# Two attentions: one mask product per head instead of two, and more of the turned copies on ScalarE

### What does this kernel compute?

```python
# A: each query keeps the n_top best admissible keys of an indexer (gathered)
logits = jnp.einsum('bqhd,bqkd->bhqk', qb, kg) * (A_HEAD_DIM ** -0.5) + bias
logits = jnp.where(valid[:, None], logits, NEG)
p = jax.nn.softmax(logits, axis=-1)
out = jnp.einsum('bhqk,bqkd->bqhd', p, vg)         # then out @ w_o
...
# B: a query sees the keys of its own chunk of 64 and of earlier ones
mask = key_chunk[None, :] <= (t // CHUNK)[:, None]
logits = jnp.einsum('bqhd,bshd->bhqs', qb, k) * (QK_DIM ** -0.5)
logits = jnp.where(mask, logits, NEG)
p = jax.nn.softmax(logits, axis=-1)
out = jnp.einsum('bhqs,bshd->bqhd', p, v)          # then out @ w_o
```

### What was edited?

In A the logits of both blocks of a pair of heads come first, and then one mask product of 384 columns a head, where there were one of 128 and one of 256. In B the two mask products of 128 columns of a head become one of 256, through a view of two stretches of the bank. The turned copies of heads 1, 4, 7, 10 and 13 are made by ScalarE in both attentions; before, ScalarE made none in A and those of heads 1 and 10 in B, and VectorE the others. In A such a copy stands behind the exponentials two heads later, in B ahead of them. The weight copies stay where they were.

```diff
-        pick_mask = sb("pick_mask", [P, NB, SEQ], BF16)
+        pick_mask = sb("pick_mask", [P, 384], BF16)
...
+        act_turns = {"A": (1, 4, 7, 10, 13), "B": (1, 4, 7, 10, 13)}
...
                         nc.tensor.matmul(psum[:, logit_bank[h % 4], c0:c0 + w],
                                          A["qT"][r0:r0 + 64, i, blk * P:blk * P + P],
-                                         A["kT"][r0:r0 + 64, 0:w], start=True, stop=False)
-                    for h in pair:
-                        ins = nc.tensor.matmul(psum[:, logit_bank[h % 4], c0:c0 + w], ident_bf[:, :],
-                                               pick_mask[:, blk, 0:w], start=False, stop=True)
-                        if blk == NB - 1:
-                            close_bank(ins, f"A.h{h}.S")
+                                         A["kT"][r0:r0 + 64, 0:w], start=blk == 0, stop=False, skip_group_check=True)
+                for h in pair:
+                    ins = nc.tensor.matmul(psum[:, logit_bank[h % 4], 0:384], ident_bf[:, :], pick_mask[:, :],
+                                           start=False, stop=True, skip_group_check=True)
+                    close_bank(ins, f"A.h{h}.S")
...
-                                     B["kT"][:, h, 0:w], start=True, stop=False, skip_group_check=True)
-                    ins = nc.tensor.matmul(out[:, c0 + w - P:c0 + w], ident_bf[:, :], chunk_mask[:, :],
-                                           start=False, stop=True, skip_group_check=True)
+                                     B["kT"][:, h, 0:w], start=blk == 0, stop=False, skip_group_check=True)
+                ins = nc.tensor.matmul(out[:, 0:512].rearrange("p (a b) -> p a b", b=256)[:, :, 0:128], ident_bf[:, :],
+                                       chunk_mask[:, :].unsqueeze(1).to_broadcast([P, 2, P]), start=False, stop=True,
+                                       skip_group_check=True)
...
+            def turned(L, h):
+                S = A if L == "A" else B
+                act.wait_ge(*full[f"{L}.h{h}.T"])
+                run(S["PT"][:, h % 2, :], psum[:, bank[f"{L}.h{h}.T"], 0:384], ACT.Copy, read[f"{L}.h{h}.T"])
...
+                    if L == "A" and h - 2 in act_turns["A"]:
+                        turned("A", h - 2)
...
-                if h in (3, 12):
-                    turned_b(h - 2)
+                if h - 2 in act_turns["B"]:
+                    turned("B", h - 2)
...
+                    if L == "A" and h - 1 in act_turns[L]:
+                        dve.wait_ge(*full[f"A.h{h - 1}.T"])
                     if h < 13:
                         row_min(h + 3)
...
-                    if L == "A" or h not in (0, 1, 10):
+                    if h not in act_turns[L] and (L == "A" or h):
                         turned(L, h)
```

More of the change, by code:

```diff
@@ L1978, in key_mask @@
                 act.wait_ge(*done[f"A.sel{blk}"])
-                run(pick_mask[:, blk, 0:w], A["score"][:, blk, 0:w], ACT.Relu, done[f"A.mask{blk}"], bias=far)
+                run(pick_mask[:, 128 * blk:128 * blk + w], A["score"][:, blk, 0:w], ACT.Relu, done[f"A.mask{blk}"], bias=far)
             def query_half(j):
@@ L2159, in _ @@
                 keys_turned(u)
-            def turned_b(h):
-                act.wait_ge(*full[f"B.h{h}.T"])
-                run(B["PT"][:, h % 2, :], psum[:, bank[f"B.h{h}.T"], 0:384], ACT.Copy, read[f"B.h{h}.T"])
             def between_b(h):
```

### Where does the old version spend its time?

The page is one execution under the profiler, slowest core; times in us unless marked ns, Lnnn a source line. Parts: engine busy times, 40 slices in busy tenths (PEclk is TensorE's granted clock), DMA queues, the critical chain, the costliest instruction groups (busy, mean ns, idle before and its releaser), DMA issues.

```text
span 1108.2 us, 17854 instructions
## 1 busy us (share of the span) xinstructions
PE 1096.9 (99%) x7009; PEld 978.5 (88%) x7009; DVE 760.1 (69%) x1059; ACT 606.5 (55%) x788; POOL 139.4 (13%) x103
## 2 busy tenths in 40 slices
PE   8999999999999999999999999999999999999997
PEld 8868888888998888888889999898899989999996
DVE  5864665656668566656557978576688577988884
ACT  6584544444699654444455546555555357546453
POOL 3633100000273530000030000000000002000003
PEclk9999999999999999999999999999999999999999
DMA  9835565556521356655555654446653566555631
GB/s 298 292 117 106 180 209 193 188 194 225 176 82 45 115 182 196 188 194 188 196 178 164 217 158 130 151 155 213 209 160 127 164 216 228 201 177 192 226 134 39
DMA packets 138929, 194.00 MB, mean 175 GB/s; under 512 B 7163, under 2 KB 113112, under 8 KB 138860
## 3 DMA queue, kind: packets, MB, share of 16 engines
q1 hardware_dynamic: 129004, 184.02, 50.4%
q10 hardware_dynamic: 9248, 8.95, 3.1%
q0 software_dynamic: 608, 0.08, 0.1%
HBM read 191.90 MB, written 6.37 MB: 179 GB/s over the span
## 4 chain that ended last, share of the span: by engine, by line
PE 93%; ACT 4%; DVE 2%; issue 1%; ACTq 0%; DVEq 0%
PE psum L624 22%; PE psum L625 22%; PE psum L626 22%; PE psum L838 11%; PE psum L842 6%; ACT arena L1745 3%; PE psum L712 2%; PE psum L742 1%; PE psum L1388 1%; PE psum L1415 1%; PE psum L1240 1%; PE psum L901 1%; PE psum L902 1%; DVE arena L2698 1%; PE psum L900 1%
## 5 line engine op out<-in xcount | busy, mean ns | idle before, releaser
L2404 DVE TENSOR_TENSOR wlo<-raw,whi 128x2048 fp32r<-128x2048 f32 (+1 forms) x134 | 302.3, 2263 | 136.0 <-ACT whi L1759 134.9
L1759 ACT ACTIVATE whi<-raw 128x2048 fp32r<-128x2048 f32 (+1 forms) x152 | 283.1, 1872 | 174.2 <-PE psum L626 126.0
L624 PE MATMUL psum<-xA,whi 128*128 128x256 f32 x840 | 239.2, 285 | 0.0
L626 PE MATMUL psum<-xA,wlo 128*128 128x256 f32 x840 | 237.6, 283 | 0.0
L625 PE MATMUL psum<-xA,whi 128*128 128x256 f32 x840 | 237.6, 283 | 0.0
L1716 POOL TENSOR_TENSOR wlo<-raw,whi 128x288 fp32r<-128x288 f32 (+3 forms) x43 | 81.8, 1929 | 745.3 <-ACT whi L1759 745.2
L624 PEld LDWEIGHTS psum<-xA,whi 128*128 128x128 f32 x840 | 160.3, 191 | 2.9 <-issue 1.7
L625 PEld LDWEIGHTS psum<-xA,whi 128*128 128x128 f32 x840 | 160.4, 191 | 1.1
L626 PEld LDWEIGHTS psum<-xA,wlo 128*128 128x128 f32 x840 | 160.3, 191 | 0.1
L838 PE MATMUL psum<-xA,whi 128*128 128x512 f32 x512 | 122.5, 391 | 0.0
L624 PE MATMUL psum<-whi,xC 128*128 128x512 f32 (+1 forms) x296 | 114.6, 387 | 0.0
(11 more groups left out here) (308 smaller groups left out, 1697.6 us busy)
## 6 DMA issues: line engine op xcount, KB each, us to landing
raw<-in_w_in SPq DMA_DIRECT2D x42, 1024.0 KB, 5.0
raw<-in_mlp_w_up SPq DMA_DIRECT2D x32, 1024.0 KB, 5.3
raw<-in_mlp_w_down SPq DMA_DIRECT2D x32, 1024.0 KB, 4.8
raw<-in_w_gate SPq DMA_DIRECT2D x11, 1024.0 KB, 5.2
raw<-in_w_up SPq DMA_DIRECT2D x11, 1024.0 KB, 6.5
down_raw<-in_w_down SPq DMA_DIRECT2D x6, 1024.0 KB, 8.1
arena<-in_w_down SPq DMA_DIRECT2D x5, 1024.0 KB, 8.5
raw<-in_b_w_o SPq DMA_DIRECT2D x4, 1024.0 KB, 4.8
```

Source lines behind the costliest of these rows:

```text
L624: nc.tensor.matmul(out, lh, rh, start=start, stop=False, skip_group_check=skip)
L626: return nc.tensor.matmul(out, ll, rh, start=False, stop=stop, skip_group_check=skip)
L1759: nc.scalar.activation(whi[split_of[c]][:, 0:n], raw_bufs[raw_of[c]][:, 0:n], ACT.Copy).then_inc(hi_sem, 1)
L2404: V.tensor_tensor(wlo[split_of[c]][:, 0:n], raw_bufs[raw_of[c]][:, 0:n], f(whi[split_of[c]][:, 0:n]), ALU.subtract).then_inc(lo_sem["dve"], 1)
```

### How fast was the old version?

| what | value |
|---|---|
| time, median of 3 runs | 1108.05 us (1107.82 to 1109.61) |
| profiled execution, its own time | 1110.28 us |
| its span | 1108.2 us, granted TensorE clock 0.996 |
| TensorE matmuls, weight loads busy | 1096.9 us (99%), 978.5 us (88%) |
| VectorE, ScalarE, GpSimd busy | 760.1 us, 606.5 us, 139.4 us |
| attention A, 70 to 80 us: busy | TensorE 10.00, VectorE 7.77, ScalarE 9.16 us |
| attention A, 80 to 96 us: busy | TensorE 16.00, VectorE 11.25, ScalarE 9.54 us |
| attention B, 343 to 358 us: busy | TensorE 14.59, VectorE 12.70, ScalarE 13.78 us |
| attention B, 358 to 372 us: busy | TensorE 13.98, VectorE 11.99, ScalarE 13.25 us |

### What did the forecast say?

TensorE, busy 99% of the span, was taken to set the pace, with ScalarE and VectorE having little slack in the attentions. First attention 2.3 us longer, second 0.6 us longer, gave 1111.0 us, range 1107.5 to 1113.0 us.

### Faster or slower?

New time over old: 1.0049, so close to no change.

The change makes the kernel slower: 1114.83 us, median of 5 runs (1112.70 to 1115.08), where the kernel before takes 1108.05 us in the same comparison. The ratio is 1.0049 with a 95% interval of 1.0038 to 1.0060, so the loss is 5.4 us (4.2 to 6.7 us). Runs of either kernel fall into two groups some 2 us apart, which the traces of all kernels seem to place long before A (granted clock 0.66 or 1.00 from 10 to 15 us), and three of the five runs after but one of the five before are of the longer group, so that the two medians differ by 6.8 us, more than the ratio says.

The account below looks back on a forecast made before the run.

Parts of the forecast that it names:

- the first attention: First attention: outputs of head 4 3.4 us later, less 0.7 us of vanished waits and 0.4 us of mask saving: 2.3 us longer.
- the wait that was to cost most: First attention: TensorE waits for ScalarE's copy of head 4, so the outputs of head 4 start 3.4 us later.
- the copy of head 1: First attention: a 0.49 us copy already ahead on ScalarE, counted in head 4 being ready at about 76.9 us.
- head 4: First attention: its copy follows a 1.91 us weight copy and head 6's exponentials; ready about 76.9 us, outputs 3.4 us later.
- vanishing waits of TensorE: First attention: waits of TensorE that vanish once head 4's outputs start later, giving back about 0.7 us.
- The saving of the masks: Both attentions: fewer mask products save TensorE 1.0 us in the first and 1.8 us in the second, together 2.8 us.
- The second attention: Second attention: three more copies, 1.5 us, on a ScalarE busy 13.25 of 14 us eat the mask saving: 0.6 us longer.

### Why was the prediction wrong, and where it was right?

The direction held: slower, by 5.4 us. The size did not: 3.0 us were forecast, 2.3 us of them in the first attention and 0.6 us in the second, and the time of 1114.83 us lies above the range, which ended at 1113.0 us. That the direction came out is in part luck: the wait that was to cost most does not show in the changed kernel, and another, which the forecast did not have, stands in its place.

**The main cause.** ScalarE copies the turned probabilities of head 1 out of PSUM bank 7 behind the exponentials of heads 2 and 3. TensorE needs bank 7 earlier than the outputs of head 1 do, for the transposes of the queries of the second half. It stands still for 3.68 us, and then works at half the full clock (granted 0.50, that is 1.2 GHz) until about 75 us. With the mask products merged and no copy moved the kernel took 1107.83 us; with the copy of head 1 moved as well it took 1112.07 us, and the first attention grew from 29.78 to 34.96 us. With all five copies of that attention on ScalarE but earlier in its order, the kernel took 1108.59 us and the first attention 30.54 us. So it is the place of a copy in ScalarE's order that costs, far more than the work.

**The step that failed: the copy of head 1.** The prediction let it delay ScalarE only, and so make head 4 later still; a wait of TensorE for this copy was put at nothing. It asked who reads the copy, and did not ask who next writes into the bank that the copy empties. The answer was in the trace of the kernel before:

```profile
65.81 0.56 DVE L2710 COPY arena<-psum 128x384 f32<-128x384 f32 x1
65.81 1.27 PE L712 MATMUL psum<-ident,arena 128*128 128x128 f32 x8
66.42 0.42 PEld L712 LDWEIGHTS psum<-ident,arena 128*128 128x128 f32 x4 [0.24 <-DVE arena L2710]
```

VectorE copied head 1 at 65.81 us, while TensorE made the first four transposes, and the weight loads of the second four waited only 0.24 us for that copy. All eight ran in one piece; now four of them wait 3.68 us. The first attention grew by 4.78 us, where 2.3 us were forecast for another reason.

**The step left out: the clock.** A stall was priced at its own length. After 3.68 us without work the granted clock was 0.50, and eight logits that take 0.93 us took 1.65 us. With useless products in the gap the clock stayed at 1.00, the kernel took 1111.66 us, and the first attention fell from 34.71 to 32.98 us. So 1.7 us of the 4.9 us that the copies cost there are the clock, and 3.2 us the stall with the shorter waits behind it. The Trainium skill, "TensorE: Matmul & The Clock Gate", "What's actually happening", says that this clock has two states, 1.2 and 2.4 GHz, and that activity is what releases the throttle; the granted 0.50 behind the stall and 1.00 with the gap filled agree.

**The step that was right, but hidden: head 4.** Its outputs were to start 3.4 us later, since its copy stands behind a weight copy of 1.91 us and the exponentials of head 6. In the changed kernel that wait is not seen, because the stall ahead of it has already let ScalarE catch up. With the copy of head 1 back on VectorE it appeared, 3.03 us long and with the half clock behind it, and the kernel took 1114.12 us. With either stall alone the first attention is about as long as with both copies late (34.96 and 35.12 against 34.71 us). The 0.7 us that vanishing waits of TensorE were to give back had no row behind it: in the first attention the kernel before shows one wait of TensorE for another engine, 0.36 us at 64.67 us, well ahead of head 4.

**The saving of the masks.** It was put at 2.8 us, of which most was to drown in the stalls and in a full ScalarE. In the first attention the mask products of a pair hold TensorE for 0.34 us instead of 0.45 us, as forecast; another 0.19 us a pair came from the logits, which now run in one piece, and this was not foreseen. In the second attention the forecast took 0.11 us a product over from the first; but there each of the two products of a head held TensorE for 0.06 us (339.46 to 339.52 us in the kernel before), and the merged one holds it for 0.11 us (344.22 to 344.33 us), so a head saves some 0.05 us, nearly all of it in its logits. That nothing of the saving stays was right in kind, but the reason is broader than the stalls: the merged products alone gave a ratio of 1.0002 (0.9989 to 1.0016) to the kernel before. In the first attention TensorE's waits for other engines rose from 0.4 to 2.2 us, so ScalarE and VectorE hold it up there as soon as it is faster. That TensorE sets the pace, as the prediction began, is only half true in the attentions: a TensorE that is 99% busy did not mean that the other engines had slack.

**The second attention.** 0.6 us longer was forecast, 1.0 us was measured (44.19 to 45.18 us in the traces). The mechanism, a full ScalarE that falls behind, was right; where it bites was not named. It is the bank of the turned outputs of heads 0 to 3, which the outputs of head 8 need: TensorE waited 1.4 us for it with five copies on ScalarE, and 0.5 us with the merged products and two.

**ScalarE's order.** In the changed kernel the turned head 1 lay ready in PSUM at about 64.8 us, and ScalarE stood idle from 64.15 to 65.90 us, waiting for the transposed queries that its program names next. The copy of 0.49 us would have fitted into what was left of that gap. The Trainium skill, "TensorE: Matmul & The Clock Gate", "Architectural detail: the array is 16× 32×32, not 1× 128×128", says that ScalarE's queue is strictly first in, first out; the trace agrees, since the copy did not go into this gap.

### What carries over to other kernels?

When copying a result out of PSUM moves to another engine, list everything that waits for its bank, the next writer as well as the reader of the copy, and look up when the new engine comes to it in its fixed order. Put it where that engine would otherwise wait: the same five copies cost 0.8 us or 4.9 us of the first attention, by place alone. Where two stalls can follow each other, mend both before judging, because the first hides the second; and price a long stall of TensorE with the half clock that followed both of them here.

### What was not expected of the hardware?

The half clock lasted longer than the idle that brought it: 3.68 us of idle were followed by 5.5 us of work at half speed (69.49 to about 75.0 us), and 3.03 us of idle, in the kernel whose copy of head 1 went back to VectorE, by some 6 us (74.28 to about 80.5 us). The idles of 0.2 to 0.8 us in the same stretches of other kernels left the granted clock at 1.00.

Float32 logits of 64 rows, eight in one run that alternates between the two halves of the partitions, took 0.86 us; split into two runs of four with the mask products between them, the same eight took 1.05 us (0.42 and 0.63 us). The order of the logits was worth more (0.19 us a pair) than the merging of the masks (0.11 us).
